# Expert products of a mixture of experts: from three passes over split weights to plain fp32 on column tiles

### What is the reference?

```python
def moe_swiglu(h, w_router, w_gate, w_up, w_down):
    logits = (ht @ w_router).astype(jnp.float32)
    top_vals, top_idx = lax.top_k(logits, TOP_K)
    gates = jax.nn.softmax(top_vals, axis=-1)
    ...
    g = lax.ragged_dot(xs, w_gate, group_sizes)     # (tokens of e, 1024) x (1024, 3584)
    u = lax.ragged_dot(xs, w_up, group_sizes)
    y = lax.ragged_dot(jax.nn.silu(g) * u, w_down, group_sizes)   # (tokens of e, 3584) x (3584, 1024)
    y = y * gates.reshape(-1)[order][:, None].astype(y.dtype)
    out = jax.ops.segment_sum(y, tok, num_segments=t)
```

### What does the change do?

The expert loop takes plain fp32 operands in one matmul in place of three passes over halves, with up to 96 tokens in place of 128. The tokens stand in three groups of 32. Column tiles 0 to 2 take one group each, with columns 0 to 383 of a 512-column weight block; column tile 3 takes columns 384 to 511 for all three groups, one after the other, so that a result lies in PSUM as 96 rows of 384 and 32 rows of 3 x 128. Silu, product, transpose, scaling by the gate, stores and the scatter follow that layout; the transposes of a chunk go from four to three. The hi and lo passes over the expert weights, the tokens and the hidden values are gone, and the ring's slots are read as they came. A further set of passes now covers what lies beyond 96 and beyond 192 tokens of an expert.

```diff
-CAP = 128
+CAP = 96
...
-HALF = SLOT // 2
-NH = 6
+TILE = 32
+TG = CAP // TILE
+WIDE = 512 * TG // (TG + 1)
+REST = 512 - WIDE
...
-                    for f in range(4):
-                        last = transpose(p[:, f * CAP:(f + 1) * CAP], HID[0:CAP, f * P:(f + 1) * P], CAP)
+                    for f in range(TG):
+                        last = transpose(p[:, f * P:(f + 1) * P], HID[:, f * P:(f + 1) * P])
                     ready(last, (key, "aT", c))
+
+                def tiles(p, xs, w_, first, done):
+
+                    for a in range(TG):
+                        t0 = a * TILE
+                        last = mm(p[t0:t0 + TILE, 0:WIDE], lhsT=xs[a], rhs=w_[:, 0:WIDE], start=first, stop=done is not None,
+                                  skip_group_check=True)
+                        if done is not None:
+                            last.then_inc(done, 1)
+                    for a in range(TG):
+                        last = mm(p[CAP:P, a * REST:(a + 1) * REST], lhsT=xs[a], rhs=w_[:, WIDE:512], start=first and a == 0,
+                                  stop=done is not None, skip_group_check=True)
+                    if done is not None:
+                        last.then_inc(done, 1)
...
-                        hl = part(n)
-                        for a in range(4):
-                            k = 4 * j + a
-                            last = three(p[0:CAP, :], (XG[:, 0, k], XG[:, 1, k]),
-                                         [w_[:, a * 512:(a + 1) * 512] for w_ in hl], k == 0, k == KT - 1)
-                            if n == FLIP0 and a == 1:
+                            pe.wait_ge(full[e_slot(q)], turn.weights(e_need(q)))
+                        for k in range(4 * j, 4 * j + 4):
+                            tiles(p, [XG[:, k, a * TILE:(a + 1) * TILE] for a in range(TG)], w_[:, k * 512:(k + 1) * 512], k == 0,
+                                  bank_full[units[(key, "gu", c, "gu".index(kind))][0]] if k == KT - 1 else None)
+                            if n == FLIP0 and k == 5:
                                 flip(0)
...
-            def hi(n, q_turn):
-
-                q, j = n // 2, n % 2
-                if j == 0:
-                    act.wait_ge(full[e_slot(q)], q_turn.weights(e_need(q)))
-                ac(w_hi(n), at(e_slot(q) * SLOT + j * HALF, HALF), ACT.Copy).then_inc(S("hi"), 1)
...
-            def lo(turn, n):
-                q, j = n // 2, n % 2
-                dve.wait_ge(S("hi"), turn.count("hi", n + 1))
-                tt(LO[e_slot(q)][:, j * HALF:(j + 1) * HALF], at(e_slot(q) * SLOT + j * HALF, HALF), w_hi(n).bitcast(fp),
-                   ALU.subtract).then_inc(S("lo"), 1)
```

More of the change, by code:

```diff
@@ L91, in trunk @@
         ident = take_c(P)
-        iota = take_c(CAP)
+        iota = take_c(P)
         gT = take_c(G_ROWS)
@@ L120, in trunk @@
         result_rows = results.rearrange("e p d -> (e p) d")
-        YF = HS[:, 1]
+        YF = at(HS0 + D, 2, WIDE)
         Tm = at(B0, 2, STEPS * PAIRS * GDIM)
@@ L197, in trunk @@
         sq1 = at(B0 + 2048, D)
-        HI = hi_lo("w_hi", HT0, NH, HALF)
         LO = [hi_lo(f"w_lo{n}", n * SLOT, SLOT) for n in range(NSLOT)]
[L201 to L210, removed]
+        XG = at(C0, KT, CAP)
+        AT = (at(C0 + 1024, TG, P), at(C0 + 1408, TG, P))
+        mo = cut(B0 + 2048, B0 + 6144)
+        PICK, SG1, HID = mo(TM, CAP), mo(WIDE), mo(WIDE)
+        PICKT, PICKR = mo(T), mo(TG, T)
         LG, SEL, RNK, EX, POS0 = (mo(TM, NE) for _ in range(5))
@@ L299, in trunk @@
         uses, units = [0] * 8, {}
+        fulls, full_at = [0] * 8, {}
         PER = {"main": [4, 4, 3, 3, 1, 1, NC_E + 1, 1], "over": [4, 4, 3, 3, 1, 1, NC_E + 1, 5]}
+        PARTS = TG + 1
+        PER_FULL = {"main": [4 * PARTS, 4 * PARTS, 3 * PARTS, 3 * PARTS, PARTS, PARTS, NC_E + 1, 1],
+                    "over": [4 * PARTS, 4 * PARTS, 3 * PARTS, 3 * PARTS, PARTS, PARTS, NC_E + 1, 5]}
         NPT = 2 * NI
[L306 to L310, removed]
+        TALLY = {"xrow": (0, 16), "slip": (0, 32), "spread": (0, 1), "d_used": (0, PARTS * (NC_E - 1)), "y_stored": (0, 48)}
         class Turn:
@@ L316, in __init__ @@
                 self.per = PER["over" if start else "main"]
+                self.per_full = PER_FULL["over" if start else "main"]
             def value(self, base, per):
@@ L326, in weights, with unit @@
                 return self.i * (3 * 16) + base
-        def unit(pe, key, b, turn=None):
+        def unit(pe, key, b, turn=None, parts=1):
             n = uses[b]
             uses[b] += 1
+            fulls[b] += parts
             units[key] = (b, n)
+            full_at[key] = fulls[b]
             if turn is not None:
@@ L341, in got @@
         def got(eng, key, turn=None):
-            b, n = units[key]
-            eng.wait_ge(bank_full[b], n + 1 if turn is None else turn.value(n + 1, turn.per[b]))
+            b, n = units[key][0], full_at[key]
+            eng.wait_ge(bank_full[b], n if turn is None else turn.value(n, turn.per_full[b]))
             return PS[b]
@@ L362, in trunk, with item_free @@
         XG_AT = 2 * items.index(("d", NC_E - 2)) + 1
[L363 to L369, removed]
+        def item_free(eng, q, turn, key):
+            kind, c = items[q]
+            if kind == "d" and c < NC_E - 1:
+                eng.wait_ge(S("d_used"), turn.count("d_used", PARTS * (c + 1)))
+            else:
                 got(eng, (key, "y", 1) if kind == "d" else (key, "gu", c, "gu".index(kind)), turn)
-            else:
-                eng.wait_ge(S("part_used"), turn.count("part_used", sum(r not in ends_bank for r in range(n + 1))))
         fparts, f_last = [], {}
@@ L939, in flip_rows @@
                     for a in range(4):
-                        last = transpose(p[:, a * CAP:(a + 1) * CAP], XROW[:, (4 * b + a) * P:(4 * b + a + 1) * P], CAP)
+                        last = transpose(p[:, a * CAP:(a + 1) * CAP], XROW[0:CAP, (4 * b + a) * P:(4 * b + a + 1) * P], CAP)
                     ready(last, (key, "xg", b))
@@ L948, in scatter @@
                 p = unit(pe, (key, "sc", n, m), (6 + m if n == 0 else 2 + m) if bt is None else 7, bt)
[L949 to L954, removed]
+                mm(p[:, 0:WIDE], lhsT=PICKT[0:CAP, m * P:(m + 1) * P], rhs=YF[0:CAP, n], start=True, stop=True)
+                for a in range(TG):
+                    last = mm(p[:, WIDE:512], lhsT=PICKR[CAP:P, a, m * P:(m + 1) * P], rhs=YF[CAP:P, n, a * REST:(a + 1) * REST],
+                              start=False, stop=(a == TG - 1), skip_group_check=True)
                 ready(last, (key, "sc", n, m))
             def expert(turn, key):
-                def part(n):
-                    pe.wait_ge(S("lo"), turn.count("lo", n + 1))
-                    return w_hi(n), LO[e_slot(n // 2)][:, n % 2 * HALF:(n % 2 + 1) * HALF]
                 def flip(c):
@@ L966, in flip, with hidden_cols @@
                     p = unit(pe, (key, "aT", c), 6, turn)
-                    for f in range(4):
-                        last = transpose(p[:, f * CAP:(f + 1) * CAP], HID[0:CAP, f * P:(f + 1) * P], CAP)
+                    for f in range(TG):
+                        last = transpose(p[:, f * P:(f + 1) * P], HID[:, f * P:(f + 1) * P])
                     ready(last, (key, "aT", c))
+                def tiles(p, xs, w_, first, done):
[5 more added lines that the diff above has]
+                            last.then_inc(done, 1)
+                    for a in range(TG):
+                        last = mm(p[CAP:P, a * REST:(a + 1) * REST], lhsT=xs[a], rhs=w_[:, WIDE:512], start=first and a == 0,
+                                  stop=done is not None, skip_group_check=True)
+                    if done is not None:
+                        last.then_inc(done, 1)
+                def hidden_cols(c, f):
+                    if f < TG:
+                        return [AT[c % 2][:, f, a * TILE:(a + 1) * TILE] for a in range(TG)]
+                    return [AT[c % 2][:, a, CAP:P] for a in range(TG)]
                 entry = list(uses)
                 for n in range(NPT):
-                    (kind, c), j = items[n // 2], n % 2
+                    q, j = n // 2, n % 2
+                    kind, c = items[q]
+                    w_ = at(e_slot(q) * SLOT, SLOT)
                     if n < 2:
@@ L979, in expert @@
                             if c == 0:
-                                acc = [unit(pe, (key, "y", b), 4 + b, turn) for b in range(2)]
-                        hl = part(n)
+                                acc = [unit(pe, (key, "y", b), 4 + b, turn, PARTS) for b in range(2)]
+                            pe.wait_ge(full[e_slot(q)], turn.weights(e_need(q)))
                         for f in (2 * j, 2 * j + 1):
                             for b in range(2):
[L984 to L989, removed]
+                                done = bank_full[4 + b] if c == NC_E - 1 and f == 3 else S("d_used") if f == 3 and b == 1 else None
```

(149 more changed lines are left out.)

42 lines of the change are left out of this document (13 added, 29 removed).

### What did one profiled run look like?

One profiled execution on the slowest core, in us unless ns is written; L12 is line 12 of the kernel. 1 busy time (PEld: TensorE's weight loads), 2 busy tenths in 40 slices (PEclk: granted clock), 3 DMA queues, 4 the chain that ended last, 5 costly groups with the idle time before them and its releaser, 6 DMA issues.

```text
span 1415.8 us, 20009 instructions
## 1 busy us (share of the span) xinstructions
PE 1393.3 (98%) x7562; PEld 1165.3 (82%) x7562; DVE 1149.6 (81%) x1153; ACT 965.2 (68%) x938; POOL 104.5 (7%) x122
## 2 busy tenths in 40 slices
PE   7999999999999999999999999999999999999998
PEld 4687899998868788888888888888888888888886
DVE  6885555555777998998898898899889889889985
ACT  5356544443775877877877787787787778777773
POOL 1743000000200500000000000000000000000110
PEclk9999999999999999999999999999999999999999
DMA  8447799543336899999999999999999999999991
GB/s 237 154 75 290 249 346 349 205 163 126 119 120 238 300 397 393 393 396 397 386 392 388 375 376 394 376 365 396 383 364 392 385 372 377 394 377 365 371 370 57
DMA packets 200900, 445.97 MB, mean 315 GB/s; under 512 B 18482, under 2 KB 27568, under 8 KB 200752
## 3 DMA queue, kind: packets, MB, share of 16 engines
q1 hardware_dynamic: 199008, 440.13, 85.4%
q0 software_dynamic: 1280, 4.20, 1.1%
q10 hardware_dynamic: 560, 0.94, 0.3%
HBM read 421.69 MB, written 21.01 MB: 313 GB/s over the span
## 4 chain that ended last, share of the span: by engine, by line
PE 90%; ACT 2%; ACTq 1%; issue 1%; DVE 0%; DVEq 0%
PE bank L442 81%; PE bank L464 3%; PE bank L721 1%; PE bank L546 1%; ACTq L1045 1%; PE bank L672 1%; PE bank L647 1%; ACT work L1441 0%; ACT w_hi L1606 0%; PE bank L929 0%; PE bank L690 0%; PE bank L950 0%; PE bank L905 0%; PE bank L470 0%; PE bank L699 0%
## 5 line engine op out<-in xcount | busy, mean ns | idle before, releaser
L2096 DVE TENSOR_TENSOR w_lo<-ring,w_hi 128x2048 fp32r<-128x2048 f32 x336 | 764.5, 2290 | 94.0 <-ACT w_hi L1606 92.6
L1606 ACT ACTIVATE w_hi<-ring 128x2048 fp32r<-128x2048 f32 x336 | 640.1, 1918 | 119.4 <-PE bank L442 117.2
L442 PE MATMUL bank<-w_hi,xg_hl 128*128 128x512 f32 x1792 | 557.0, 392 | 0.0
L442 PEld LDWEIGHTS bank<-w_hi,xg_hl 128*128 128x128 f32 x1792 | 332.8, 188 | 67.2
L442 PE MATMUL bank<-w_lo,xg_hl 128*128 128x512 f32 x896 | 349.4, 390 | 0.0
L442 PE MATMUL bank<-w_hi,at_hl 128*128 128x512 f32 x896 | 277.5, 391 | 0.0
L442 PEld LDWEIGHTS bank<-w_lo,xg_hl 128*128 128x128 f32 x896 | 168.1, 188 | 35.7
L442 PEld LDWEIGHTS bank<-w_hi,at_hl 128*128 128x128 f32 x896 | 167.0, 188 | 34.0
L442 PE MATMUL bank<-w_lo,at_hl 128*128 128x512 f32 x448 | 174.5, 390 | 0.0
L1969 DVE TENSOR_TENSOR fpart_hl<-ring,fpart_hl 128x1024 fp32r<-128x1024 f32 x66 | 80.5, 1224 | 75.1 <-ACT fpart_hl L1511 74.9
L442 PE MATMUL bank<-ht_hl,fpart_hl 128*128 128x256 f32 x1056 | 128.0, 283 | 0.0
(11 more groups left out here) (269 smaller groups left out, 1039.6 us busy)
## 6 DMA issues: line engine op xcount, KB each, us to landing
ring<-in_l_moe_w_gate SPq DMA_DIRECT2D x56, 2048.0 KB, 9.3
ring<-in_l_moe_w_up SPq DMA_DIRECT2D x56, 2048.0 KB, 9.2
ring<-in_l_moe_w_down SPq DMA_DIRECT2D x56, 2048.0 KB, 9.2
ring<-in_l_ffn_w_gate SPq DMA_DIRECT2D x5, 2048.0 KB, 13.7
ring<-in_l_ffn_w_up SPq DMA_DIRECT2D x5, 2048.0 KB, 16.6
ring<-in_l_ffn_w_down SPq DMA_DIRECT2D x5, 2048.0 KB, 15.5
buckets<-work SPq DMA_DIRECT2D x17, 512.0 KB, 16.4
results<-work SPq DMA_DIRECT2D x17, 512.0 KB, 12.6
```

The source lines that it names most:

```text
L442: last = mm(p, lhsT=xs[a], rhs=ws[b], start=start and q == 0, stop=stop and q == 2, **kw)
L1606: ac(w_hi(n), at(e_slot(q) * SLOT + j * HALF, HALF), ACT.Copy).then_inc(S("hi"), 1)
L2096: tt(LO[e_slot(q)][:, j * HALF:(j + 1) * HALF], at(e_slot(q) * SLOT + j * HALF, HALF), w_hi(n).bitcast(fp), ALU.subtract).then_inc(S("lo"), 1)
```

### What were the times without the change?

| what | before |
|---|---|
| time, median of 3 runs (lowest, highest) | 1418.24 us (1417.03, 1420.1) |
| span of the profiled execution | 1415.8 us |
| TensorE busy, matmuls | 1393.3 us (98%) |
| VectorE busy | 1149.6 us (81%) |
| ScalarE busy | 965.2 us (68%) |
| VectorE writing the lo half of expert weights | 764.5 us, 336 operations |
| ScalarE writing the hi half of expert weights | 640.1 us, 336 operations |
| chain of work that ended last, TensorE's share | 90% |
| HBM read | 421.69 MB |

### Faster or slower?

The edit cost 2.2% of the run time.

The changed kernel takes 1449.97 us (median of 4 runs, 1447.47 to 1452.46) against 1418.57 us before: a ratio of 1.0218, with a 95% interval of 1.0198 to 1.0239. It is slower by some 31 us.

A forecast was written before the change was run, and what follows sets the result against it. TensorE was taken to bound the expert stage; streaming (-20 to +4 us), saved transposes (-12) and tile changes (0 to +21), with entry and tail cancelling, were summed to about -6 us: 1412 us, range 1388 to 1480.

The forecast's parts named there:

- a hold-up at the fourth column tile: Expert loop: six records in a row on the fourth tile delay the others; 855 ns a slice, about 1680 us over 1344 slices.
- The middle: Central value of the predicted change in the kernel's time, given as about -6 us.
- streaming: Expert products on TensorE: a slice goes from 655 ns to 640 to 658 ns, -20 to +4 us over the stage.
- transposes: Expert chunks on TensorE: one transpose in four goes, saving some 12 us at 0.2 us each.
- changes of tile: Expert stage: about 128 switches between column tiles and whole array may drain TensorE for 0.166 us each, 0 to +21 us.
- Column tiles run side by side in plain fp32: Expert products: tiles stream at once, as the state-space stage's 128-column records 27.4 ns apart show; 640 to 658 ns a slice.
- What a slice cost before: Old expert loop: three matmuls of 512 columns at 218 ns each, 655 ns; 880 us for 1344 slices.
- ScalarE and VectorE are off the path: Expert stage: their passes over the weights (640.1 and 764.5 us busy) only fed TensorE ahead of time.
- The DMA share near one leaves little beyond TensorE's own saving: Expert stage: weight loads already run at 377 to 394 GB/s, so little more can be gained.
- Entry and tail cancel within 3 us: Start and end of the expert stage: their changes offset each other to within 3 us.

### Why was the prediction wrong?

The prediction was 1412 us, faster, within 1388 to 1480; measured were 1449.97 us, slower by 2.18%. The range held the time, the direction was missed. That the range held it is in part luck: a saving that was taken some 40 us too small offsets most of a cost of 52 us that was left out, and the way to the slower side that was named, a hold-up at the fourth column tile, did not come. The middle was also added up wrongly: -8 for streaming, -12 for transposes and +10 for changes of tile are -10 us, not -6.

**The main cause, which no term of the sum held: TensorE's loop became too long to stay in its instruction buffer, the memory that its instructions are fetched into.** An expert's loop body grew from 1080 instructions (504 products and 36 transposes, each with a weight load) to 4032 for the products alone. Instruction packets rose from 32 to 170. Before, none started between 561.4 and 1408.4 us; after, one started about every 7 us, 18 for an expert. At each of seven jumps back TensorE rested 5.2 us, waiting for nothing else that the profile shows, until 2.8 to 2.9 us after such a packet had started. It then ran some 4.5 us at the lower clock (a granted share of 0.51 of the full one): 7.4 us a boundary, 52 us in all.

The runs bear it out. With the same work in loops of two experts, three jumps back in place of seven, the kernel took 1419.15 us, 7.7 us less for each jump that went. The old kernel, its loop stretched to four experts, fetched 66 packets in place of 32 and rested 2.6 us at its one jump, again until 2.9 us after a packet. With the eight experts written out, no jump at all, and a seventh of the weight bytes left out, so that the loads could keep up, the changed kernel took 1395.19 us.

The Trainium skill, "Runtime: NRT & Kernel Launch", section "Instruction fetch mechanics", says that TensorE's instruction memory holds 2048 instructions and is refilled in blocks of 16 KiB, 256 instructions each, and that a taken branch whose target is not in the current window of two pages stalls until the target page is fetched. The traces agree on the block (a packet is 2.79 MB / 170 = 16 KB) and on the stall (5.2 us at each jump). A window of two pages would be 512 instructions, and there they differ: the old loop of 1080 was not fetched again, so the measurement decides. Where between 1080, which stay, and 4032, which do not, the edge lies was not measured.

How the 29.9 us between the two spans (1445.7 and 1415.8 us) come about, from the traces:

| part | predicted, us | measured, us |
|---|---|---|
| streaming the products | -20 to +4 | -47.0 |
| transposes saved, and changes to and from the full array | -12, and 0 to +21 | +19.6 together |
| rests at the jump back, and the clock after them | not in the sum | +52.1 |
| entry | within 3 with the tail | -3.3 |
| tail | within 3 with the entry | +7.6 |

The parts make 29.0 us.

**Column tiles run side by side in plain fp32: right.** The prediction read that from 96 records of 128 columns that start 27 ns apart, and gave 640 to 658 ns a slice (128 rows of a 512-column weight block; an expert has 168, the eight have 1344). Measured are 0.645 us. That is also why the feared case, six records in a row on the fourth tile holding up the others, did not come.

**What a slice cost before: mis-sized.** 100 us by 458 records gave 218 ns a product and 655 ns a slice, and transposes were put at 0.2 us. The timeline of the kernel before, at a transpose of a hidden chunk, shows both wrong:

```profile
639.77 0.39 PE L442 MATMUL bank<-w_lo,xg_hl 128*128 128x512 f32 x1
640.00 0.61 PE L442 MATMUL bank<-w_hi,xg_hl 128*128 128x512 f32 x2
640.45 0.39 PE L442 MATMUL bank<-w_lo,xg_hl 128*128 128x512 f32 x1
640.68 0.60 PE L464 MATMUL bank<-work 128*128 128x128 f32 x4
641.03 0.71 PE L442 MATMUL bank<-w_hi,xg_hl 128*128 128x512 f32 x2
641.59 0.40 PE L442 MATMUL bank<-w_lo,xg_hl 128*128 128x512 f32 x1
```

Between two `w_lo` products, which stand one to a slice, lie 640.45 - 639.77 = 0.68 us. With the transposes between them it is 641.59 - 640.45 = 1.14 us, so the four cost 0.46 us, under 0.12 each. Cheap transposes among the 458 had made the products look cheaper than they were. An expert before took (1406.6 - 456.8) / 8 = 118.7 us; its 168 slices of 0.68 are 114.2 of them, which leaves 4.5 for its 36 transposes. Against 0.645 after, 1344 slices save 47 us, where the middle of the prediction had 8.

**Changes between tiles and the full array: in the sum, but too small.** The same place after:

```profile
653.82 0.50 PE L959 MATMUL bank<-ring,work 128*32 128x384 f32 x3
...
654.14 0.50 PE L959 MATMUL bank<-ring,work 128*32 128x384 f32 x3
654.18 0.71 PE L964 MATMUL bank<-ring,work 128*32 128x128 f32 x5
654.82 0.55 PE L455 MATMUL bank<-work 128*128 128x128 f32 x3
655.30 0.52 PE L959 MATMUL bank<-ring,work 128*32 128x384 f32 x3
```

From 654.14 to 655.30 us is 1.16 us where a half slice is 0.32: the three transposes cost 0.84 us, 0.38 more than four did before. Over the 56 chunks that is 21 us. By the experts' times it is 19.6: an expert's 115.3 us less 168 slices of 0.645 leaves 6.9 us, against 4.5 before. The -12 us of saved transposes was at most 56 x 0.12 = 7 us, and the changes, about 26 us by that, lie above the 21 that were allowed for them. The Trainium skill, "TensorEngine Tiling (Array Packing)", section "Key Properties", says that a change of tiling mode drains the engine. The distances agree, 0.84 us for three transposes among column tiles and 0.46 for four in the full array; no run changed the transposes alone, so the drain as their cause is argued.

**ScalarE and VectorE are off the path: right.** They fell from 68% and 81% busy to 22% and 25%, and the table adds up to within 1 us without a saving from them.

**The DMA share near one leaves little beyond TensorE's own saving: right, and stronger than said.** Without its jumps the changed kernel needs 382 GB/s. With the eight experts written out it took 1413.77 us with all weights, where waits for them took 11.1 us, and 1395.19 us with a seventh of their bytes left out.

**Entry and tail cancel within 3 us: not quite, they add 4.3.** The entry is 3.3 us shorter, but from the last product to the end went 9.2 us before and 16.8 us after. The chain after the last product (start, length, what; "issue" is time in which TensorE waits for nothing that the profile shows):

```profile
1429.60 1.00 issue
1430.60 0.88 PE bank L940 x2
1431.48 1.26 PE bank L942 x6
1432.74 1.58 PE bank L940 x2
1434.32 1.57 PE bank L942 x6
```

The scatter now has four products where it had one, and most of it runs at the lower clock, with a granted share of 0.50 between 1432 and 1442.2 us: a group of eight records takes 3.15 us, where the first, in part at the full clock, takes 2.1, and two records of 512 columns took 0.92 at the full clock before. In the run written out with fewer weight bytes the same scatter had a granted share of 0.96, a group took 1.7 us, and the stretch 12.9 us. So about half of the 7.6 us is the four products and half the clock; why it fell in the one run and not in the other stays open.

### What carries over to other kernels?

When a change multiplies an engine's instructions, count those of its loop's body, not only the time each takes: here a loop that grew about fourfold cost 7.4 us at each jump back, and the count of instruction packets in the profile, 170 for 32, shows it. Take the price of an operation from the distance of two starts in a timeline, not from records by time over a stretch that mixes cheap and dear ones. And a saving on the bounding engine ends where the next limit stands, here the stream of weights at 382 GB/s.

### What did the runs show of the hardware?

Instructions that follow one another in memory were fetched fast enough for one of them every 27 ns (24 in a slice of 0.645 us) beside a weight stream at a DMA share of 1.03: only the jump cost time. In the changed kernel the rest at a jump did not depend on the body's length, 5.2 us with one expert in it and 5.2 us with two. In all eleven rests (seven, three with two experts in a turn, and the 2.6 us of the stretched old kernel) TensorE's first product came 2.8 to 3.0 us after the start of an instruction packet.
